# The decay-input product of a diffusion step spread over three groups of output partitions

### What is the reference?

```python
gq, gk, gv, gr, gaf, gab, sq, sk, sv, gate_a, gate_b = _split_in(h @ w_in)   # gaf, gab: 16 columns each
...
log_a_f = jax.nn.log_sigmoid((gaf @ w_dec_f + b_dec_f).astype(jnp.float32)) / GLA_TAU
log_a_b = jax.nn.log_sigmoid((gab @ w_dec_b + b_dec_b).astype(jnp.float32)) / GLA_TAU
```

### What was edited?

The 16 k tiles are dealt out in turn to three groups of 32 output partitions: group 0 (partitions 0 to 31) accumulates six of them, groups 1 and 2 five each. The three partial sums are not added up where they are made: the decay weights lie in `wdec` three times, one copy under each group, so that the following product over 128 rows sums them. Row 96 of `wdec` holds the bias, rows 97 to 127 are zero, and rows 96 to 127 of `gaT` are ones.

```diff
--- before.py
+++ after.py
@@ -53,6 +53,8 @@
 COL_SKV = COL_SQ + SH * HD
 COL_GATE_A = COL_SKV + 2 * SKV * HD
 COL_GATE_B = COL_GATE_A + D
+
+GA_TILES = 3
 
 SLOTS = 4
 SLOT = 2048
@@ -528,8 +530,11 @@
             pool.wait_ge(h_m, KT)
             pool.wait_ge(wdec0, 1)
             for dr, (w, b) in enumerate((("w_dec_f", "b_dec_f"), ("w_dec_b", "b_dec_b"))):
-                pool.dma_start(wdec[RANK * dr:RANK * dr + RANK, dr, :], T[w][0]).then_inc(s_wdec, 16)
-                pool.dma_start(wdec[2 * RANK:2 * RANK + 1, dr, :], T[b]).then_inc(s_wdec, 16)
+                for g in range(GA_TILES):
+                    at = 2 * RANK * g + RANK * dr
+                    pool.dma_start(wdec[at:at + RANK, dr, :], T[w][0]).then_inc(s_wdec, 16)
+                at = 2 * RANK * GA_TILES
+                pool.dma_start(wdec[at:at + 1, dr, :], T[b]).then_inc(s_wdec, 16)
             pool.wait_ge(g_b, 2 * GH)
             pool.dma_start(glag, row_bcast(T["g_gla"][0])).then_inc(gg_ld, 16)
             pool.wait_ge(piece_used, SP + 4 * KT)
@@ -774,23 +779,25 @@
 
             pe.wait_ge(ga_w, 16)
             gaw = ar[:, 27264:27264 + KT * 2 * RANK].rearrange("p (k n) -> p k n", k=KT)
-            for k in range(KT):
-                pe.matmul(ps[0:2 * RANK, 6, :], gaw[:, k, :], hT[:, k, 0:LAT], start=(k == 0), stop=(k == KT - 1))
-                mm = pe.matmul(ps[0:2 * RANK, 7, 0:CTX], gaw[:, k, :], hT[:, k, LAT:TOK],
-                               start=(k == 0), stop=(k == KT - 1))
+            for k0 in range(0, KT, GA_TILES):
+                for bank, lo, n in ((6, 0, LAT), (7, LAT, CTX)):
+                    for k in range(k0, min(k0 + GA_TILES, KT)):
+                        at = 2 * RANK * (k - k0)
+                        mm = pe.matmul(ps[at:at + 2 * RANK, bank, 0:n], gaw[:, k, :], hT[:, k, lo:lo + n],
+                                       start=(k0 == 0), stop=(k + GA_TILES >= KT))
             mm.then_inc(ga_pe, 1)
 
             def z_products(h):
 
                 if h == 0:
                     pe.wait_ge(ga_ev, 2)
-                    pe.wait_ge(s_wdec, 64)
+                    pe.wait_ge(s_wdec, 32 * (GA_TILES + 1))
                 else:
                     pe.wait_ge(z_rd, 2 * h)
                 for dr in range(2):
-                    w = wdec[0:2 * RANK + 1, dr, h * GK:(h + 1) * GK]
-                    pe.matmul(ps[:, 6 + dr, :], w, gaT[0:2 * RANK + 1, 0:LAT], start=True, stop=True)
-                    mm = pe.matmul(ps[:, 5, dr * CTX:(dr + 1) * CTX], w, gaT[0:2 * RANK + 1, LAT:TOK],
+                    w = wdec[:, dr, h * GK:(h + 1) * GK]
+                    pe.matmul(ps[:, 6 + dr, :], w, gaT[:, 0:LAT], start=True, stop=True)
+                    mm = pe.matmul(ps[:, 5, dr * CTX:(dr + 1) * CTX], w, gaT[:, LAT:TOK],
                                    start=True, stop=True, skip_group_check=True)
                 mm.then_inc(z_pe, 1)
 
@@ -1196,8 +1203,9 @@
                     .then_inc(pj_ev, 1)
             act.wait_ge(ga_pe, 1)
             act.wait_ge(wdec0, 1)
-            act.activation(gaT[0:2 * RANK, 0:LAT], ps[0:2 * RANK, 6, :], ACT.Copy).then_inc(ga_ev, 1)
-            act.activation(gaT[0:2 * RANK, LAT:TOK], ps[0:2 * RANK, 7, 0:CTX], ACT.Copy).then_inc(ga_ev, 1)
+            n = 2 * RANK * GA_TILES
+            act.activation(gaT[0:n, 0:LAT], ps[0:n, 6, :], ACT.Copy).then_inc(ga_ev, 1)
+            act.activation(gaT[0:n, LAT:TOK], ps[0:n, 7, 0:CTX], ACT.Copy).then_inc(ga_ev, 1)
 
             def gla_abs_exp(h):
 
@@ -1498,8 +1506,8 @@
                 if k + AHEAD < KT:
                     modulate(k + AHEAD)
                 sp.chunk(0, k, k + 1)
-            dve.memset(gaT[2 * RANK:2 * RANK + 1, :], 1.0)
-            dve.memset(wdec[0:2 * RANK + 1, :, :], 0.0).then_inc(wdec0, 1)
+            dve.memset(gaT[2 * RANK * GA_TILES:, :], 1.0)
+            dve.memset(wdec[:, :, :], 0.0).then_inc(wdec0, 1)
             sp.chunk(1)
             dve.wait_ge(s_cst, 32)
```

### Where does the old version spend its time?

The page is one execution under the profiler, slowest core; times in us unless marked ns, Lnnn a source line. Parts: engine busy times, 40 slices in busy tenths (PEclk is TensorE's granted clock), DMA queues, the critical chain, the costliest instruction groups (busy, mean ns, idle before and its releaser), DMA issues.

```text
span 3160.5 us, 38421 instructions
## 1 busy us (share of the span) xinstructions
PE 2923.6 (93%) x14181; PEld 2128.4 (67%) x14181; DVE 1929.2 (61%) x2026; ACT 1610.2 (51%) x1934; POOL 281.4 (9%) x183
## 2 busy tenths in 40 slices
PE   5899998899787999999999998799999999999993
PEld 1697646798454878878787885466666666666662
DVE  1434663434665444444444546688888888888884
ACT  2235423333355434443343342477777777777773
POOL 0000010000001100000000000012121112112111
PEclk7899999899898999999999999799999999999997
DMA  9522374222123222222234227999999999999994
GB/s 403 207 67 67 130 263 160 65 74 77 49 79 108 82 69 95 80 83 80 75 129 168 70 85 288 379 403 396 387 390 378 391 391 379 383 390 383 386 391 183
DMA packets 136065, 684.44 MB, mean 217 GB/s; under 512 B 13876, under 2 KB 13956, under 8 KB 66108
## 3 DMA queue, kind: packets, MB, share of 16 engines
q1 hardware_dynamic: 121920, 608.21, 50.1%
q0 software_dynamic: 12000, 74.89, 7.3%
q10 hardware_dynamic: 2064, 0.26, 0.1%
HBM read 651.78 MB, written 31.60 MB: 216 GB/s over the span
## 4 chain that ended last, share of the span: by engine, by line
PE 83%; DVE 7%; DMA 5%; ACT 2%; issue 1%; SPq 0%; POOL 0%; DVEq 0%; ACTq 0%; POOLq 0%; PEldq 0%
PE ps L729 35%; PE ps L1110 22%; PE ps L1137 11%; PE ps L748 4%; PE ps L755 3%; DMA ring<-w_mod 3%; ACT ar L1328 1%; PE ps L689 1%; DVE soft L1676 1%; DVE ar L1674 1%; PE ps L1083 1%; DMA ar<-w_exp_gate 1%; DVE ar L1691 1%; PE ps L847 1%; PE ps L1047 1%
## 5 line engine op out<-in xcount | busy, mean ns | idle before, releaser
L729 PE MATMUL ps<-split_weights,split_tokens 128*128 128x512 f32 x5040 | 1159.4, 391 | 20.6 <-DVE split_tokens L426 8.6
L729 PEld LDWEIGHTS ps<-split_weights,split_tokens 128*128 128x128 f32 x5040 | 947.8, 189 | 230.5 <-issue 14.9
L423 DVE TENSOR_TENSOR split_weights<-ring,split_weights 128x512 fp32r<-128x512 f32 x400 | 278.3, 696 | 763.6 <-ACT split_tokens L420 753.4
L1110 PE MATMUL ps<-split_experts,split_xsT 128*80 128x512 f32 x3072 | 713.9, 394 | 10.5 <-DVE split_experts L1814 10.5
L419 ACT ACTIVATE split_weights<-ring 128x512 fp32r<-128x512 f32 x400 | 253.1, 633 | 812.9 <-PE ps L729 646.6
L1110 PEld LDWEIGHTS ps<-split_experts,split_xsT 128*80 128x80 f32 x3072 | 456.4, 149 | 266.7 <-DVE split_experts L1814 14.4
L1814 DVE TENSOR_TENSOR split_experts<-hT,split_experts 128x2048 fp32r<-128x2048 f32 x240 | 548.2, 2289 | 82.1 <-ACT split_experts L1418 82.1
L1418 ACT ACTIVATE split_experts<-hT 128x2048 fp32r<-128x2048 f32 x240 | 461.1, 1921 | 158.1 <-PE ps L1110 109.5
L1137 PE MATMUL ps<-split_experts,split_hidT 128*80 128x512 f32 x1536 | 361.0, 394 | 0.0
L1137 PEld LDWEIGHTS ps<-split_experts,split_hidT 128*80 128x80 f32 x1536 | 225.5, 148 | 121.9
L426 DVE TENSOR_TENSOR split_tokens<-hT,split_tokens 128x640 fp32r<-128x640 f32 x320 | 263.2, 822 | 0.0
(11 more groups left out here) (256 smaller groups left out, 1876.7 us busy)
## 6 DMA issues: line engine op xcount, KB each, us to landing
ring<-w_mod SPq DMA_DIRECT2D x96, 1024.0 KB, 6.7
hT<-w_exp_gate SPq DMA_DIRECT2D x80, 1024.0 KB, 7.5
hT<-w_exp_up SPq DMA_DIRECT2D x80, 1024.0 KB, 7.2
hT<-w_exp_down SPq DMA_DIRECT2D x80, 1024.0 KB, 9.7
ring<-w_in SPq DMA_DIRECT2D x68, 1024.0 KB, 5.1
ring<-w_exp_gate SPq DMA_DIRECT2D x32, 1024.0 KB, 7.8
ring<-w_exp_up SPq DMA_DIRECT2D x32, 1024.0 KB, 10.5
ring<-w_exp_down SPq DMA_DIRECT2D x32, 1024.0 KB, 7.8
```

The source lines that it names most:

```text
L423: a = self.eng.tensor_tensor(spW[:, s, 1, :], raw, spW[:, s, 0, :].bitcast(F32), ALU.subtract)
L729: mm = pe.matmul(ps[:, b, :], spX[:, s, x, b * P:(b + 1) * P], spW[:, s, w, :], start=(k == 0 and x == w), stop=(k == n_k - 1 and x == 1))
L1110: mm = pe.matmul(ps[0:CAP, bank + i, :], xsT[:, x, k, :], spE[:, s, w, col:col + BANK], start=(k == 0 and x == w), stop=(k == KT - 1 and x ...
```

### How long did it take before?

| | before |
|---|---|
| median of 3 runs | 3161.82 us (3159.26 to 3161.97) |
| the profiled execution's own time | 3162.3 us |
| its span | 3160.5 us |
| TensorE matmul busy | 2923.6 us (93%) |
| TensorE weight loads busy | 2128.4 us (67%) |
| VectorE / ScalarE busy | 1929.2 us (61%) / 1610.2 us (51%) |
| share of the chain that ended last: TensorE | 83% |
| granted TensorE clock, 228.2 to 246.3 us and 246.3 to 358 us | 1.00 |

### What was predicted before the run?

TensorE was taken to bound the kernel at the 17.34 us decay-input product; five steps of 1.6 us plus a 1.08 us k tile make about 9 us, so 8.3 us go: forecast 3153.5 us, range 3150 to 3158.

### What happened to the run time?

The edit hardly moved the run time (-0.36%).

| | before | after |
|---|---|---|
| median of 7 runs each | 3161.82 us (3159.26 to 3164.27) | 3150.47 us (3148.22 to 3152.43) |
| span of the profiled execution | 3160.5 us | 3149.8 us |
| decay-input product | 17.34 us | 6.58 us |
| values' chunks with the decay products, TensorE busy | 119.42 us | 117.84 us |
| ratio of the times | | 0.9964, 95% interval 0.9953 to 0.9976 |

What follows compares the result with a forecast made beforehand.

Steps and rivals of the forecast that it cites:

- the step of three k tiles: In the decay-input product, three k tiles on three groups: 1.6 us, from 1.1 us latent and 0.5 us context columns.
- one lone k tile: The last k tile of the decay-input product, alone after five steps of three: 1.08 us.
- The latent part: Matmuls of 512 latent columns in the decay-input product: about 1.1 us for three k tiles.
- The context part: Matmuls of 128 context columns there: 0.5 us for three k tiles, only partly hiding 0.66 us of weight loads.
- the 64 weight loads in a row: Claimed floor of the decay-input product: 6.9 us, so 10.4 us the most that can go.
- The term that was missing: Decay products after the decay-input product: contraction over 128 rows in place of 33, same columns, added cost called small, no gain counted.
- three pieces of it: Pieces of the next chunk ready when TensorE is done sooner: about 10 us of its work, ScalarE free for the fourth.
- The copies out of PSUM: Evictions after the decay-input product: same columns, only more partitions, so little added.
- four more small weight transfers: Extra decay weight loading, wanted only after the decay-input product; counted among the small additions.
- The strongest way to slower: Granted clock 5% lower over the next 240 us costs 12 us against 8 won: some 3166 us; slower given 0.03.

### Why the prediction came out as it did

The change cut the time from 3161.82 to 3150.47 us, by 11.35 us (ratio 0.9964, 0.9953 to 0.9976). The forecast was 3153.5 us, 8.3 us less, with a range of 3150 to 3158 us: the side was right and the time inside the range, but the gain was undersized by 3 us.

**The main cause.** The product that makes the decay inputs used 32 of TensorE's 128 output partitions and kept the engine for 17.34 us, on the path that sets the end. On three groups it takes 6.58 us, 10.76 us less. With all k tiles put back on one group, in the new order and with the following decay products still over 128 rows, it took 17.34 us again, and the kernel 3163.45 us beside 3163.84 us for the kernel before. The Trainium skill says the same of tiles of the array ("TensorEngine Tiling (Array Packing)", Key Properties: "Tiles operate independently: Different tiles can execute LdWeights and Matmul in parallel"), and the trace agrees: three weight loads of 110 ns fill 0.12 us, and six records of products 1.06 us.

**The term that was mis-sized: the step of three k tiles.** The forecast put 1.1 us for its latent columns and 0.5 us for its context columns; five such steps and one lone k tile made 9 us. Measured, a step takes 1.08 us with both products in it, which is what one k tile alone took before (17.34 / 16 = 1.08 us). Both parts were too large.

- The latent part was read from the lengths of records, 1.04 us for the two of one product and 1.20 us for eight on four groups. Records overlap their successors. By the starts, one latent product held TensorE for 0.86 us. The 1.20 us were also taken at a mean clock of 0.85; at 1.00 eight such records took 1.07 us.
- The context part was put at 0.5 us since six weight loads of 110 ns seemed to go one after the other. The loads of the groups overlap each other as the products do, and the context product takes the 0.22 us that it took alone. The forecast's reading that before the change these products lay in the gaps of the latent ones was wrong as well: they were 0.22 of the 1.08 us.

For the same reason the 64 weight loads in a row, 6.9 us, were not the least that the stage could take: it took 6.58 us, and with four groups 4.44 us.

**What sets the stage.** The busiest group's k tiles, each 1.08 us:

| groups | k tiles on the busiest | stage, us |
|---|---|---|
| 1 | 16 | 17.34 |
| 2 | 8 | 8.74 |
| 3 | 6 | 6.58 |
| 4 (bias left out) | 4 | 4.44 |

Each k tile taken off the busiest group saves 1.07 to 1.08 us, from 16 down to 4, and each stage is 0.1 us or a little more above its k tiles (6 x 1.08 = 6.48 us against 6.58). The order in which the products stand in the program is not part of it: with latent and context products of a k tile next to each other, the three groups also took 6.58 us.

**The term that was missing: the decay products.** The forecast had their time unchanged, as their columns are. They run between the k tiles of the next two chunks, and over 128 rows in place of 33 each set of four gave TensorE back after 2.08 us and not 2.35, and started 0.10 to 0.13 us sooner. In the stretch of the two chunks that is 117.84 us of TensorE time and not 119.42, 1.58 us less. The kernel with one group and 128 rows shows the same (2.08 us a set, 117.84 us the stretch) without three groups. The Trainium skill has two statements that bear on it, both in "TensorEngine Tiling (Array Packing)": a change of tiling mode drains the engine (Key Properties), and contractions of at most 64 rows are those for row tiling (When to Use Tiling). The trace agrees so far as that, ahead of a product of 33 rows, the weight load has no lead (0.01 us against 0.23 us over 128 rows). The way out of such a set, 0.31 us against 0.14, is also as long as the way from the 32-column product into the chunk, 0.31 us. That a change of mode is the reason is argued, not shown: no run took other numbers of rows for the decay products.

**What held.** Apart from the clock (next paragraph) nothing took the gain back. TensorE went into the third chunk without a wait, as three pieces of it were ready. The copies out of PSUM cost the same for 96 partitions as for 32 (596 and 589 ns), and four more small weight transfers delayed nothing. The gain reached the end: the span fell by 10.7 us.

**The strongest way to slower came only in small.** A lower granted clock after the denser stage would have cost 12 us. The clock was 1.00 in the stage, 0.99 in the stretch after it (1.00 before), and 0.961 in the mean against 0.960. Right behind that stretch, after TensorE had waited 4.17 us for VectorE, it stayed at 0.50 longer than before, and the same work took 5.41 us in place of 4.34, 1.1 us more. The denser stage is not shown to be the cause: these few microseconds of work took 4.49 us with the other order on three groups, 4.53 us on two groups, 5.15 us on four and 5.29 us on one, each in one profiled execution.

**What the parts add up to.** 10.76 and 1.58 us are 12.3 us. Less the 1.1 us of the lower clock and the 0.5 us by which the product started later, that is the 10.7 us by which the span fell. The medians differ by 11.35 us, with 7.6 to 14.9 us as the interval, so they do not resolve the smaller parts.

### What carries over to other kernels?

A product with at most 32 output partitions and a long contraction can be dealt out over groups of 32, and if another product follows, the partial sums need no addition: repeat that product's weights once for each group, and the contraction sums them. Size it by the k tiles of the busiest group at the time that one takes alone (here 1.08 us), with nothing added for weight loads, and take that time from the distance of the starts, since the records are longer than that. Check first that TensorE has no idle time behind the stage, since otherwise it would only wait longer. A product over 33 rows was here not cheaper than one over 128 with as many columns: if the missing rows can be zeros at no cost, compare both in the trace.

### What was not expected of the hardware?

- Weight loads into different groups of 32 output partitions run at the same time: 64 loads of 110 ns filled 6.9 us on one group, 2.7 us on three, 1.9 us on four.
- Two products in a row for the same group do not hold up the products for the others: 6.58 us with either order. With the context product of the first group ahead of the second group's latent product in the program, all six latent records still started before the first context record.
- Products over 33 rows held TensorE longer than those over 128 rows, 2.35 against 2.08 us for the same columns, and their first weight load was not taken ahead of the products before it.
- After a wait of 4.2 us TensorE's granted clock was 0.50, and the same eight records took 1.94 us there and 1.07 us at 1.00.
